# The order of row tiles inside a pair of heads, in a three-layer block kernel on one Trainium2 core

## The chip, the core and the metric

The kernel runs on one core of one Trainium2 chip. The metric is the device time of one execution in microseconds. Three runs were made of the kernel before: median 2072.43 us (2072.26 to 2073.07).

## The reference, cut to what matters

The reference is a network of two blocks on 512 tokens of width 1024. The first block has two layers. Each layer normalizes its input, projects it, runs three attentions side by side, gates each result, and projects the three back. The second block has a recurrent branch and a dilated attention; the change does not touch its order. The attentions of the first block all go over queries in blocks of 128 and see the keys up to the end of the query's block:

```python
for i in range(seq // Q_BLOCK):            # 4 blocks of 128 queries
    q0, q1 = i * Q_BLOCK, (i + 1) * Q_BLOCK
    s = jnp.einsum('bhcqd,bhckd->bhcqk', q[:, :, :, q0:q1], k[:, :, :, :q1]) * scale
...
    z = jnp.einsum('bhqd,bhkd->bhqk', q[:, :, q0:q1], k[:, :, :q1]) * scale
    log_keep = jnp.where(strict, jax.nn.log_sigmoid(-z), 0.0)
    log_rest = lax.cumsum(log_keep, axis=3, reverse=True) - log_keep
```

- **diff**: 4 heads, each with two score maps; two softmaxes, the second is subtracted with a factor, then the values and a norm per row.
- **sb** (stick breaking): 8 heads; a sigmoid, and a running product of one minus the sigmoid from the last key to the first.
- **fox** (forgetting): 8 heads; a softmax with a learned decay in the scores.

So the query block i needs a row of i + 1 key blocks of 128: one, two, three or four. The blocks do not depend on each other.

## The kernel before, in words

`plan()` (L50) writes one list of steps, and each engine (TensorE or PE, ScalarE or ACT, VectorE or DVE, GpSimd or POOL, and the DMA queue of SyncE or SP) walks through that list and issues its own part of every step. Nothing is reordered at run time: each engine works its instructions in order and waits on semaphores.

**Projections.** All weights stream in as 274 blocks of 512 KB through a ring of four. ACT copies a block to a rounded high part (`high`, L791, issued two blocks ahead), POOL subtracts to get the low part (L565), and PE makes three products for each (L582 to L587). A block runs over four tiles of 128; in the attentions it is split into two halves of two tiles, twelve products of 512 columns each.

**Attentions.** An attention takes 16 units of work: unit n is pair of heads n // 4 (in diff: the two maps of a head) and row tile i = n % 4. Its row has i + 1 key blocks (`geometry`, L446). There are 19 steps (`attention`, L86), each in two parts, and they overlap three units: in step n

- PE makes the scores of unit n (`scores`, L662; lines L673 to L682) for two maps into the banks S0 and S1, turns the weights of unit n - 1 by transposes (`turn`, L687, L695) and multiplies the turned weights of unit n - 2 by the values (`values`, L699, lines L713, L715, L719). Both maps of a unit are turned into the one bank BT, the second map in part 1, after ACT's copy (L959) and DVE's subtraction of the low part (L1327) have freed the bank. In diff there is one map to turn, and one copy by ACT (L961).
- ACT copies the turned weights, then softens unit n (`soften`, L927): exponentials (L946) in diff and fox, four sigmoids (L939, L940) in sb.
- DVE finds the maxima of unit n (L1291), subtracts, writes the outputs of unit n - 2 (`outputs`, L1335, lines L1344 to L1356), and in sb makes the sticks (`stick`, L1271: a scan L1278 and a product L1279 for each map). In diff it scales and combines the two maps (L1310 to L1316); the combine L1316 frees the bank S1 for the second scores of the next unit.

When the four units of a pair are done, PE turns the pair's outputs (`heads_turn`, L724, line L730), also into BT, DVE gates them (L1372), ACT copies (L982) and DVE subtracts (L1376). The steps in which that happens are a table:

```python
HEADS_AT = {"diff": (10, 13, 16, 18), "sb": (11, 13, 16, 18), "fox": (12, 14, 16, 18), "dil": (8, 13, 17, 18)}
```

**Weaving.** `weave` (L65) puts half blocks of projections between the parts of the steps, so that PE has work while ACT and DVE soften. In diff there are 16 half blocks up to step 10 and 8 over the rest; in sb 16 up to part 1 of step 7, 8 up to step 11, and then one half block before each step and none before its part 1; in fox 16 and 8 in the same way up to step 11, and after the scores of step 11 none: the tail of fox has no projection to go between its units. Just ahead of the steps 5 of diff and 11 of sb and fox ACT drains the gate's projection and loads two tables for it (L875, L898).

Of the kernel before, what the change touches and what calls it, by code (L numbers as in the profile page):

```python
# [258 lines left out]
def build(nc, x, wstream, w_ff, f_bias, lam_vec, subln, gains, post_gains, masks, ident_in, sel_in, rope1, positions,  # L259
# [186 lines left out]
    def geometry(kind, a, i):  # L446

        first = max(i - 1, 0) if kind == "dil" and a == 0 else 0
        return first, i + 1 - first

    def mask_of(kind, a, i, kb):
# [4 lines left out]
            return ("mod4", "mod16")[a - 1] + ("d" if kb == i else "")  # L456
        return {"diff": "chunk", "sb": "strict", "fox": "causal"}[kind] if kb == i else None

    def p_slot(kind, n, a):
        return (n % 2) * (3 if kind == "dil" else 2) + a  # L460

# [70 lines left out]
    with nc.Block() as block:  # L532
# [44 lines left out]
        def _(pe):  # L577
# [82 lines left out]
                    tr.then_inc(filled(("rope", gi, j)), 1)  # L660

            def scores(l, kind, n):  # L662
                p, i = n // 4, n % 4
                for a in unit_maps(kind):
                    first, nb = geometry(kind, a, i)
                    if earlier(("S", l, kind, n, a))[1] > 0:
                        pe.wait_ge(*earlier(("S", l, kind, n, a)))
                    to = bank_of(("S", l, kind, n, a))
                    rows, keys = slice(i * P, (i + 1) * P), slice(first * P, (first + nb) * P)
                    if kind == "dil":  # L670
                        pe.matmul(to[:, 0:nb * P], q2[:, a * H2 + p, rows], k2[:, a * H2 + p, keys], start=True, stop=False)  # L671
                    else:
                        pe.matmul(to[:, 0:nb * P], q_dup[:, p, a, rows], k_hl[:, p, a, keys], start=True, stop=False)  # L673
                        pe.matmul(to[:, 0:nb * P], q_low[:, p, a, rows], k_hl[:, p, a, keys], start=False, stop=False)  # L674
                    if kind == "fox":

                        pe.matmul(to[:, 0:nb * P], sel_r[:, 2 * p + a:2 * p + a + 1].broadcast_to([P, P]), ck[:, 0:nb * P],
                                  start=False, stop=False)
                    masked = [kb for kb in range(first, first + nb) if mask_of(kind, a, i, kb)]
                    for kb in masked:  # L680
                        cols = slice((kb - first) * P, (kb - first + 1) * P)
                        mm = pe.matmul(to[:, cols], mask_b[:, len(MASKS), :],  # L682
                                       mask_b[:, MASKS.index(mask_of(kind, a, i, kb)), :],
                                       start=False, stop=(kb == masked[-1]))
                    mm.then_inc(filled(("S", l, kind, n, a)), 1)

            def turn(l, kind, n, a):  # L687

                _, nb = geometry(kind, a, n % 4)
                if earlier(("T", l, kind, n, a))[1] > 0:  # L690
                    pe.wait_ge(*earlier(("T", l, kind, n, a)))
                to = bank_of(("T", l, kind, n, a))
                pe.wait_ge(*drained(("S", l, kind, n, 1 if kind == "diff" else a)))
                for kb in range(nb):
                    tr = pe.transpose(to[:, kb * P:(kb + 1) * P],  # L695
                                      probs[:, p_slot(kind, n, a), kb * P:(kb + 1) * P], ident[:, :])
                tr.then_inc(filled(("T", l, kind, n, a)), 1)

            def values(l, kind, n):  # L699

                p, i = n // 4, n % 4
                if earlier(("O", l, kind, n))[1] > 0:
                    pe.wait_ge(*earlier(("O", l, kind, n)))
                to = bank_of(("O", l, kind, n))
                for a in value_maps(kind):
                    first, nb = geometry(kind, a, i)
                    pe.wait_ge(*drained(("T", l, kind, n, a)))
                    slot = USE["map", l, kind, n, a] % 3
                    for kb in range(nb):
                        keys = slice(kb * P, (kb + 1) * P)  # L710
                        if kind in ("sb", "fox"):
                            v, o = vhl[:, kb, 2 * p + a], to[:, a * P:(a + 1) * P]
                            pe.matmul(o, pt_hl[:, slot, 0, keys], v.rearrange("p h d -> p (h d)"),  # L713
                                      start=(kb == 0), stop=False)
                            mm = pe.matmul(o[:, HD:P], pt_hl[:, slot, 1, keys], v[:, 1, :],  # L715
                                           start=False, stop=(kb == nb - 1))
                            continue
                        v, at_ = (v2, (a * H2 + p) * P) if kind == "dil" else (vv, p * P)
                        mm = pe.matmul(to[:, 0:P], probs_t[:, slot, keys], v[:, first + kb, at_:at_ + P],  # L719
                                       start=(a == 0 and kb == 0),  # L720
                                       stop=(a == value_maps(kind)[-1] and kb == nb - 1))
                    mm.then_inc(s_pv_done, 1)
# [59 lines left out]
        def _(act):  # L782
# [144 lines left out]
            def soften(l, kind, n):  # L927

                par = n % 2
                if n >= 2:  # L930
                    act.wait_ge(*full(("T", l, kind, n - 2, value_maps(kind)[-1])))
                for a in unit_maps(kind):
                    _, nb = geometry(kind, a, n % 4)
                    row = probs[:, p_slot(kind, n, a), 0:nb * P]
                    ps = bank_of(("S", l, kind, n, a))[:, 0:nb * P]
                    if kind == "sb":

                        act.wait_ge(*full(("S", l, kind, n, a)))
                        nc.scalar.activation(row, ps, ACT.Sigmoid)  # L939
                        nc.scalar.activation(ps, ps, ACT.Sigmoid, scale=-1.0).then_inc(s_sticks, 1)  # L940
                        continue
                    if kind != "dil" or a == 0:
                        act.wait_ge(s_rows_max, MARKS["rows_max", (l, kind, n, a)])
                    b = 0 if kind == "dil" else a
                    in_bank = kind == "diff" and a == 1
                    nc.scalar.activation(ps if in_bank else row, ps, ACT.Exp, bias=nmax[:, par, b:b + 1],  # L946
                                         accum_out=sums[:, par, a:a + 1])\
                        .then_inc(s_soft if in_bank else freed(("S", l, kind, n, a)), 1)

            def turned(l, kind, n, a):  # L950

                _, nb = geometry(kind, a, n % 4)
                m = USE["map", l, kind, n, a]
                act.wait_ge(*full(("T", l, kind, n, a)))
                if m > 2:
                    act.wait_ge(s_pv_done, m - 2)
                ps = bank_of(("T", l, kind, n, a))[:, 0:nb * P]
                if kind in ("sb", "fox"):
                    nc.scalar.activation(pt_hl[:, m % 3, 0, 0:nb * P], ps, ACT.Copy).then_inc(s_p_high, 1)  # L959
                    return  # L960
                nc.scalar.activation(probs_t[:, m % 3, 0:nb * P], ps, ACT.Copy).then_inc(freed(("T", l, kind, n, a)), 1)  # L961
# [137 lines left out]
        def _(dve):  # L1099
# [170 lines left out]

            def stick(l, kind, n, a):  # L1271

                _, nb = geometry(kind, a, n % 4)
                row = probs[:, p_slot(kind, n, a), 0:nb * P - 1]
                ps = bank_of(("S", l, kind, n, a))
                back = ps[:, 0:nb * P][:, ::-1]
                dve.wait_ge(s_sticks, MARKS["sticks", (l, kind, n, a)])
                link(nc.vector.tensor_tensor_scan(back, back, zero[:, 0:1].broadcast_to([P, nb * P]), 1.0, ALU.mult, ALU.add))  # L1278
                nc.vector.tensor_tensor(row, ps[:, 1:nb * P], row, ALU.mult).then_inc(freed(("S", l, kind, n, a)), 1)  # L1279

            def maxima(l, kind, n):

                par = n % 2
                for a in unit_maps(kind):
                    _, nb = geometry(kind, a, n % 4)
                    dve.wait_ge(*full(("S", l, kind, n, a)))
                    ps = bank_of(("S", l, kind, n, a))
                    if kind == "dil":
# [8 lines left out]
            def inverses(l, kind, n):  # L1297
# [11 lines left out]
                    return  # L1309
                link(nc.vector.reciprocal(rinv[:, n % 4, 0:2], sums[:, par, 0:2]))  # L1310
                if kind == "diff":
                    _, nb = geometry(kind, 0, n % 4)
                    r0, r1 = probs[:, p_slot(kind, n, 0), 0:nb * P], bank_of(("S", l, kind, n, 1))[:, 0:nb * P]
                    link(nc.vector.tensor_tensor(rinv[:, n % 4, 1:2], rinv[:, n % 4, 1:2], lam[:, 4:5], ALU.mult))
                    link(nc.vector.tensor_scalar(r0, r0, rinv[:, n % 4, 0:1], None, ALU.mult))
# [2 lines left out]

            def turned(l, kind, n, a):

                _, nb = geometry(kind, a, n % 4)
                m = USE["map", l, kind, n, a]
                ps = bank_of(("T", l, kind, n, a))[:, 0:nb * P]
                done = freed(("T", l, kind, n, a))
# [9 lines left out]

            def outputs(l, kind, n):  # L1335

                p, i = n // 4, n % 4
                dve.wait_ge(s_pv_done, USE["map", l, kind, n, value_maps(kind)[-1]] + 1)
                dst = y_tok[:, p, i, :]
                o = bank[BO]  # L1340
# [292 lines left out]
```

## Time and profile before

| what | value |
|---|---|
| median of 3 runs | 2072.43 us (2072.26 to 2073.07) |
| the profiled execution's own time | 2071.82 us |
| its span, from the first to the last instruction | 2069.9 us |
| mean granted clock of TensorE | 0.968 |
| busy: PE, PEld (weight loads) | 1942.2 us (94%), 1598.2 us (77%) |
| busy: ACT, DVE, POOL | 888.1 us (43%), 764.2 us (37%), 660.3 us (32%) |
| HBM read | 155.97 MB, 78 GB/s over the span |

The time of an execution is its span and some 2 us around it. Busy shares are means over the whole span; what a change inside the attentions does has to be read in their stretches. A line of the profile names the engine, the operation, what it writes and reads, and after a bar the busy time, the mean duration of one and the idle time of the engine just before, with who ended it. A clock of 1.00 is 2.4 GHz, one of 0.50 is 1.2 GHz. In the first layer the diff attention lies at 97 to 206 us of the span, sb at 212 to 355, fox at 383 to 510; the second layer is the same some 532 us later.

### The profile page before, as it was taken

To read this page: it belongs to the slowest core of one execution; us is meant where nothing else is said; L and a number is where in the kernel's file an instruction comes from. 1 tells how busy PE (TensorE), PEld (TensorE's weight loads), DVE (VectorE), ACT (ScalarE), POOL (GpSimd) and SP (SyncE) were. 2 spreads that over 40 slices of the span, in tenths; PEclk is the share of its full clock that TensorE was granted. 3 is DMA by queue.
4 is the path that set the end of the run, shared out by engine and by line. 5 is a ranking of instruction groups with operands and counts; after the bars stand their busy time and mean duration, and the time that the engine had idled before them with its cause. 6 is when DMAs were issued, how large, how long until landed. Compare 5 with 4: busy or idle time off the path is not lost.

```text
span 2069.9 us, 25679 instructions
## 1 busy us (share of the span) xinstructions
PE 1942.2 (94%) x9552; PEld 1598.2 (77%) x9552; DVE 764.2 (37%) x1393; ACT 888.1 (43%) x1743; POOL 660.3 (32%) x278
## 2 busy tenths in 40 slices
PE   8998998998899899799889989999999999999998
PEld 6876877877777778687777768888778878888886
DVE  3444555334443455534441682100252431111102
ACT  4555464344455555444443462323353343332222
POOL 2421321321233223132123343444302424444442
PEclk9999999998899999899979999999999999999999
DMA  4211211211322121121143122222201232232322
GB/s 148 91 64 49 64 60 42 84 59 55 119 81 75 49 72 62 41 82 52 41 147 97 61 92 82 92 92 92 86 7 42 101 122 92 92 102 92 102 92 92
DMA packets 44572, 163.80 MB, mean 79 GB/s; under 512 B 6192, under 2 KB 6448, under 8 KB 43824
## 3 DMA queue, kind: packets, MB, share of 16 engines
q1 hardware_dynamic: 42640, 148.65, 22.2%
q10 hardware_dynamic: 1824, 13.63, 1.7%
q8 instruction: 77, 1.26, 0.3%
q14 instruction: 31, 0.25, 0.0%
HBM read 155.97 MB, written 6.29 MB: 78 GB/s over the span
## 4 chain that ended last, share of the span: by engine, by line
PE 79%; DVE 11%; ACT 7%; issue 3%; DMA 0%; POOL 0%; DVEq 0%; ACTq 0%; POOLq 0%; SPq 0%
PE bank L582 11%; PE bank L583 11%; PE bank L584 11%; PE bank L585 10%; PE bank L586 10%; PE bank L587 10%; PE bank L695 3%; PE bank L713 2%; PE bank L673 1%; PE bank L719 1%; ACT probs L946 1%; PE bank L674 1%; PE bank L671 1%; PE bank L635 1%; PE bank L715 1%
## 5 line engine op out<-in xcount | busy, mean ns | idle before, releaser
L565 POOL TENSOR_TENSOR w_hl<-w_raw,w_hl 128x1024 fp32r<-128x1024 f32 x274 | 660.1, 2414 | 1385.4 <-ACT w_hl L796 1384.8
L796 ACT ACTIVATE w_hl<-w_raw 128x1024 fp32r<-128x1024 f32 x274 | 287.6, 1059 | 352.1 <-DMA w_raw<-wstream 351.6
L582 PE MATMUL bank<-act_hl,w_hl 128*128 128x512 f32 x1056 | 431.9, 409 | 4.3 <-DVE act_hl L1139 2.1
L583 PE MATMUL bank<-act_hl,w_hl 128*128 128x512 f32 x1056 | 416.8, 395 | 0.0
L584 PE MATMUL bank<-act_hl,w_hl 128*128 128x512 f32 x1056 | 416.7, 395 | 0.0
L585 PE MATMUL bank<-w_hl,act_hl 128*128 128x512 f32 x672 | 264.7, 394 | 3.4 <-POOL w_hl L565 2.3
L587 PE MATMUL bank<-w_hl,act_hl 128*128 128x512 f32 x672 | 262.2, 390 | 0.0
L586 PE MATMUL bank<-w_hl,act_hl 128*128 128x512 f32 x672 | 262.0, 390 | 0.0
L582 PEld LDWEIGHTS bank<-act_hl,w_hl 128*128 128x128 f32 x1056 | 202.7, 192 | 48.7 <-issue 5.2
L584 PEld LDWEIGHTS bank<-act_hl,w_hl 128*128 128x128 f32 x1056 | 201.3, 191 | 43.9
L583 PEld LDWEIGHTS bank<-act_hl,w_hl 128*128 128x128 f32 x1056 | 202.5, 192 | 41.0 <-issue 2.2
L959 ACT ACTIVATE pt_hl<-bank 128x128 fp32r<-128x128 f32 (+3 forms) x128 | 56.1, 439 | 238.4 <-PE bank L695 238.2
L585 PEld LDWEIGHTS bank<-w_hl,act_hl 128*128 128x128 f32 x672 | 126.6, 188 | 29.4 <-issue 2.5
L587 PEld LDWEIGHTS bank<-w_hl,act_hl 128*128 128x128 f32 x672 | 126.5, 188 | 26.8
L586 PEld LDWEIGHTS bank<-w_hl,act_hl 128*128 128x128 f32 x672 | 126.7, 189 | 25.6
L1327 DVE TENSOR_TENSOR pt_hl<-bank,pt_hl 128x128 fp32r<-128x128 f32 (+3 forms) x128 | 62.7, 490 | 157.2 <-ACT pt_hl L959 156.0
L695 PE MATMUL bank<-ident,probs 128*128 128x128 f32 x508 | 93.3, 288 | 22.2 <-DVE pt_hl L1327 19.5
L1291 DVE TENSOR_REDUCE nmax<-bank 128x1 f32<-128x128 f32 (+3 forms) x128 | 60.5, 489 | 104.5 <-PE bank L682 102.9
L673 PE MATMUL bank<-k_hl,q_dup 128*128 128x128 f32 (+1 forms) x192 | 69.6, 363 | 18.1 <-DVE probs L1316 18.1
L695 PEld LDWEIGHTS bank<-ident,probs 128*128 128x128 f32 x508 | 59.8, 146 | 31.8 <-DVE pt_hl L1327 24.2
L1221 DVE TENSOR_TENSOR probs<-bank,probs 128x512 f32<-128x512 f32 x22 | 15.1, 688 | 186.7 <-PE bank L584 186.7
L585 PE MATMUL bank<-w_hl,y_hl 128*128 128x512 f32 x192 | 78.9, 411 | 4.7 <-DVE q_low L1235 4.7
(216 smaller groups left out, 2911.1 us busy)
## 6 DMA issues: line engine op xcount, KB each, us to landing
w_raw<-wstream SPq DMA_DIRECT2D x274, 512.0 KB, 3.5
x_spill<-x_res ACTq DMA_DIRECT2D x2, 2048.0 KB, 6.9
x_res<-x_spill ACTq DMA_DIRECT2D x2, 2048.0 KB, 8.1
x_res<-x SPq DMA_DIRECT2D x4, 512.0 KB, 5.2
g_post<-post_gains ACTq DMA_DIRECT2D x4, 512.0 KB, 3.4
x_res<-x ACTq DMA_DIRECT2D x1, 2048.0 KB, 7.7
out<-x_res SPq DMA_DIRECT2D x4, 512.0 KB, 2.6
probs<-w_gates ACTq DMA_DIRECT2D x1, 1024.0 KB, 9.7
```

The costliest lines, as they stand in the source:

```text
L565: nc.gpsimd.tensor_tensor(w_hl[:, slot, 1].rearrange("p c n -> p (c n)"), w_raw[:, slot, :], w_hl[:, slot, 0].rearrange("p c n -> p (c n)" ...
L582: pe.matmul(out_ap, wh, ah, start=start, stop=False)
L583: pe.matmul(out_ap, wh, al, start=False, stop=False)
L584: return pe.matmul(out_ap, wl, ah, start=False, stop=stop)
L585: pe.matmul(out_ap, ah, wh, start=start, stop=False)
L586: pe.matmul(out_ap, ah, wl, start=False, stop=False)
L587: return pe.matmul(out_ap, al, wh, start=False, stop=stop)
L673: pe.matmul(to[:, 0:nb * P], q_dup[:, p, a, rows], k_hl[:, p, a, keys], start=True, stop=False)
L695: tr = pe.transpose(to[:, kb * P:(kb + 1) * P], probs[:, p_slot(kind, n, a), kb * P:(kb + 1) * P], ident[:, :])
L796: nc.scalar.activation(w_hl[:, b % RING, 0].rearrange("p c n -> p (c n)"), w_raw[:, b % RING, :], ACT.Copy).then_inc(s_high_done, 1)
L1291: nc.vector.tensor_reduce(nmax[:, par, a:a + 1], ps[:, 0:nb * P], AX.X, ALU.max, negate=True)\
L1327: nc.vector.tensor_tensor(pt_hl[:, m % 3, 1, 0:nb * P], ps, pt_hl[:, m % 3, 0, 0:nb * P].bitcast(f32), ALU.subtract).then_inc(done, 1)
```

## The change

In the first block's attentions the row tile of unit n becomes 3 - n % 4: the units of a pair go from the row of four key blocks to that of one. The dilated attention (dil) keeps its order. The steps, the projections between them, the banks and the semaphores' counts stay; only the row number that each engine computes from n is another, at all places where the first block uses it.

```diff
+    def row_tile(kind, n):
+
+        return n % 4 if kind == "dil" else 3 - n % 4
...
             def scores(l, kind, n):
-                p, i = n // 4, n % 4
+                p, i = n // 4, row_tile(kind, n)
...
             def turn(l, kind, n, a):
 
-                _, nb = geometry(kind, a, n % 4)
+                _, nb = geometry(kind, a, row_tile(kind, n))
...
             def values(l, kind, n):
 
-                p, i = n // 4, n % 4
+                p, i = n // 4, row_tile(kind, n)
...
             def outputs(l, kind, n):
 
-                p, i = n // 4, n % 4
+                p, i = n // 4, row_tile(kind, n)
```

The other six places (`soften`, ACT's `turned`, `stick`, `maxima`, `inverses`, DVE's `turned`) replace `n % 4` by `row_tile(kind, n)` in the call of `geometry`, as `turn` does.

## Rows read from the trace of the kernel before

**Rows 1.** The page's part 4: the chain that ended last, share by engine.
```profile
PE 79%; DVE 11%; ACT 7%; issue 3%; DMA 0%; POOL 0%; DVEq 0%; ACTq 0%; POOLq 0%; SPq 0%
```
**Rows 2.** Stretches: us, busy of PE, PEld, DVE, ACT, POOL, clock, DMA share, GB/s.
```profile
300.17:346.05 45.88, 34.50 (x195) 28.21 (x194) 24.98 (x43) 17.16 (x38) 7.15 (x3) 0.92 0.11 35
473.93:510.31 36.38, 27.86 (x168) 23.62 (x166) 20.60 (x47) 15.06 (x39) 0.00 (x0) 0.80 0.05 15
1006.40:1042.78 36.38, 27.85 (x168) 23.62 (x166) 20.61 (x47) 15.05 (x39) 0.00 (x0) 0.80 0.04 15
```
**Rows 3.** PE by line: diff 96.99:212.35 (first), sb 300.17:346.05 (two), fox 473.93:510.31 (two).
```profile
L673 PE MATMUL bank<-k_hl,q_dup 128*128 128x128 f32 (+3 forms) x33 | 12.0, 365 | 9.1 <-DVE probs L1316 9.1
...
L695 PE MATMUL bank<-ident,probs 128*128 128x128 f32 x34 | 6.1, 285 | 3.1 <-DVE pt_hl L1327 3.1
L730 PE MATMUL bank<-ident,y_tok 128*128 128x128 f32 x10 | 2.4, 372 | 8.2 <-DVE pt_hl L1327 8.2
...
L695 PE MATMUL bank<-ident,probs 128*128 128x128 f32 x34 | 7.1, 323 | 3.7 <-DVE pt_hl L1327 3.7
L730 PE MATMUL bank<-ident,y_tok 128*128 128x128 f32 x16 | 3.5, 359 | 4.8 <-DVE pt_hl L1327 3.8 <-DVE y_tok L1356 1.0
```
**Rows 4.** VectorE by line and form: the sticks of four key blocks and of one.
```profile
L1278 DVE TENSOR_TENSOR_SCAN bank<-bank,zero 128x512 f32<-128x512 f32 x16 | 19.6, 1226 | 0.5
L1279 DVE TENSOR_TENSOR probs<-bank,probs 128x511 f32<-128x511 f32 x16 | 11.1, 691 | 0.6
...
L1278 DVE TENSOR_TENSOR_SCAN bank<-bank,zero 128x128 f32<-128x128 f32 x16 | 6.8, 423 | 4.2 <-ACT bank L940 4.2
L1279 DVE TENSOR_TENSOR probs<-bank,probs 128x127 f32<-128x127 f32 x16 | 4.7, 291 | 0.6
```
**Rows 5.** Stretches: fox scores of units 11 and 12, values of 11, a half block.
```profile
473.93:475.45 1.52, 1.52 (x9) 0.89 (x7) 0.49 (x1) 1.50 (x4) 0.00 (x0) 1.00 0.25 27
477.91:478.85 0.94, 0.94 (x11) 0.92 (x9) 0.43 (x2) 0.77 (x3) 0.00 (x0) 1.00 0.00 0
485.04:486.87 1.83, 1.83 (x17) 1.83 (x17) 1.23 (x3) 0.72 (x3) 0.00 (x0) 1.00 0.00 0
315.57:318.39 2.82, 2.82 (x15) 2.34 (x14) 1.72 (x5) 1.55 (x2) 0.91 (x1) 1.00 0.05 19
```
**Rows 6.** Timeline: start, us, instruction [idle before]: head turns of sb, steps 11 and 13.
```profile
307.66 0.43 PE L730 MATMUL bank<-ident,y_tok 128*128 128x128 f32 x1 [4.16 <-DVE pt_hl L1327]
...
323.88 0.33 PE L730 MATMUL bank<-ident,y_tok 128*128 128x128 f32 x1 [2.68 <-DVE pt_hl L1327]
```
**Rows 7.** Timeline of the fox tail: second turn of unit 11, the four head turns.
```profile
481.40 0.66 PE L695 MATMUL bank<-ident,probs 128*128 128x128 f32 x4 [0.15 <-DVE pt_hl L1327]
482.09 0.60 ACT L959 ACTIVATE pt_hl<-bank 128x512 fp32r<-128x512 f32 x1 [0.77 <-PE bank L695]
482.72 0.69 DVE L1327 TENSOR_TENSOR pt_hl<-bank,pt_hl 128x512 fp32r<-128x512 f32 x1 [0.68 <-ACT pt_hl L959]
483.47 0.66 PE L730 MATMUL bank<-ident,y_tok 128*128 128x128 f32 x4 [1.41 <-DVE pt_hl L1327]
484.22 0.69 DVE L1372 SCALAR_TENSOR_TENSOR y_tmp<-bank,gate 128x512 f32<-128x512 f32 x1 [0.73 <-DVE rinv L1310]
486.33 0.76 DVE L1291 TENSOR_REDUCE nmax<-bank 128x1 f32<-128x256 f32 x2
...
491.54 0.33 PE L730 MATMUL bank<-ident,y_tok 128*128 128x128 f32 x1 [0.96 <-DVE pt_hl L1327]
...
504.19 0.47 PE L730 MATMUL bank<-ident,y_tok 128*128 128x128 f32 x1 [1.41 <-DVE pt_hl L1327]
...
509.56 0.45 PE L730 MATMUL bank<-ident,y_tok 128*128 128x128 f32 x1 [1.01 <-DVE y_tok L1356]
```
**Rows 8.** Stretches: granted clock behind the sb head turn of step 11; end of fox.
```profile
307.75:311.16 3.41, 3.41 (x11) 2.82 (x12) 1.38 (x2) 0.63 (x1) 0.00 (x0) 0.50 0.00 0
...
498.89:512.55 13.66, 11.23 (x49) 10.28 (x47) 5.38 (x10) 2.96 (x5) 0.00 (x0) 0.50 0.02 3
```

More of the change, by code:

```diff
@@ L932, in soften @@
                 for a in unit_maps(kind):
-                    _, nb = geometry(kind, a, n % 4)
+                    _, nb = geometry(kind, a, row_tile(kind, n))
                     row = probs[:, p_slot(kind, n, a), 0:nb * P]
@@ L950, in turned @@
             def turned(l, kind, n, a):
-                _, nb = geometry(kind, a, n % 4)
+                _, nb = geometry(kind, a, row_tile(kind, n))
                 m = USE["map", l, kind, n, a]
@@ L1271, in stick @@
             def stick(l, kind, n, a):
-                _, nb = geometry(kind, a, n % 4)
+                _, nb = geometry(kind, a, row_tile(kind, n))
                 row = probs[:, p_slot(kind, n, a), 0:nb * P - 1]
@@ L1284, in maxima @@
                 for a in unit_maps(kind):
-                    _, nb = geometry(kind, a, n % 4)
+                    _, nb = geometry(kind, a, row_tile(kind, n))
                     dve.wait_ge(*full(("S", l, kind, n, a)))
@@ L1311, in inverses @@
                 if kind == "diff":
-                    _, nb = geometry(kind, 0, n % 4)
+                    _, nb = geometry(kind, 0, row_tile(kind, n))
                     r0, r1 = probs[:, p_slot(kind, n, 0), 0:nb * P], bank_of(("S", l, kind, n, 1))[:, 0:nb * P]
@@ L1319, in turned @@
             def turned(l, kind, n, a):
-                _, nb = geometry(kind, a, n % 4)
+                _, nb = geometry(kind, a, row_tile(kind, n))
                 m = USE["map", l, kind, n, a]
```

## The prediction

> **What bounds the kernel now.** I read the chain of waits first: 79% of it lies on TensorE, 11% on VectorE, 7% on ScalarE [rows 1]. So TensorE sets the time, except where it waits inside the attentions. Next the stretches by engine: in the first layer TensorE is busy 34.50 of 45.88 us in the later half of the sb attention, and 27.86 of 36.38 us in the tail of the fox attention, where no projection blocks are left to weave in; the second layer's tail repeats this to 0.01 us [rows 2]. Then TensorE's idle time by line: 9.1 us in the diff attention, all before the scores (L673), released by VectorE's combine L1316; 3.1 + 8.2 us in the later sb; 3.7 + 4.8 us in the fox tail, before the turns (L695, L730), released by the subtraction L1327 [rows 3]. A shift of units can only change such stalls, and the clock that they leave behind: the granted clock is 0.50 (1.2 GHz) after several of them, for 13.66 us at the end of fox [rows 8]. Busy work is the same set of instructions in both orders.
>
> **What the change does.** Units of 1, 2, 3, 4 key blocks per pair now come as 4, 3, 2, 1. In the cycle each unit has other neighbours, and, what counts more, each fixed step (the head turns at steps 10 to 18, the table loads, the uncovered steps) meets a unit of another length. No instruction is added. No projection block, DMA issue, POOL subtraction or ScalarE weight copy moves in the order of steps; a longer unit in front of a weight copy delays it by a microsecond at most, behind a lead of two blocks of about 5.6 us (a half block takes 2.82 us [rows 5]): costed at nothing. Without that lead the price would be that microsecond per block.
>
> **Prices by length.** Four blocks against one: scores 1.52 against 0.94 us, the value products of four blocks 1.83, so 0.46 a block [rows 5]; the scan 1.23 against 0.42 and the product behind it 0.69 against 0.29 [rows 4], so the sticks of a unit (two maps) cost VectorE 3.84 against 1.43. A turn of four blocks returns its bank after 2.07 us: turn at 481.40, copy at 482.09, subtraction at 482.72, next turn at 483.47 [rows 7]. For one block I take 1.05: copy and subtraction pass 0.3 each, as the one-block product does [rows 4], and 0.4 lies before the copy.
>
> **sb, per layer.** At step 11 the first head turn waits 4.16 us [rows 6]: its bank is freed by a subtraction queued behind the sticks of unit 11. That unit goes from four blocks to one: 2.4 off the sticks, 0.6 off the sigmoids before them, while TensorE comes 0.8 sooner to the turn: -2.2. At step 13 unit 12 (turned) goes from one to four blocks and unit 13 (sticks) from two to three; the head turn's 2.68 [rows 6] becomes 3.65, and the turn before it, free now, waits 1.2: +2.2. Unit 12's long sticks hold the score bank until 14.5 us into the stretch, where TensorE asks at 13.2: +1.3. Steps 14 to 16 end on unit 15, four blocks now, one then: of 4.0 us of stalls (rest of the two sb groups: 3.1 + 8.2 - 4.2 - 2.7 - 0.4 of steps 11 and 12) 1.0 stays: -3.0. The small waits of step 12 and of the gate's bank before step 11: -0.8. **Sum -2.5.**
>
> **diff, per layer.** The next scores need the bank that this unit's combine frees. A pass over a row grows 0.4 from one block to four [rows 4]; the chain holds two exponentials, a scaling and a combine in series, and the scores, so it grows 1.8; the previous unit's copy before it adds up to 0.65. Cover is the projection between two units: one half block in most steps, two early on, none between 13 and 14. Behind units 4, 9, 12, 13 the chain becomes longer (four, three, four, three blocks for one, two, one, two): +0.5, +1.0, +1.2, +1.7; the last is the step with no half block to cover it. Behind 6, 10, 11, 14, 15 it becomes shorter: -0.65, -0.25, -1.1, -0.85, -0.7. **Sum +0.85.**
>
> **fox, per layer.** At step 7 the turn behind the drain of the keys waits 2.9 (the drain keeps its length): -0.35 for shorter maxima. In the tail more long units lie ahead of the uncovered part: it begins 2.8 us later (scores 0.6, eight turned blocks 0.8, three value blocks 1.4), with that much less left. From the first scores of step 11, at 473.93, head turns now start at 483.47, 491.54, 504.19, 509.56 [rows 7], and the tail ends 0.75 after: 36.4 [rows 2]. The same count in the new order, at full clock: the first at 7.9 (unit 11's turns loop in 1.05); VectorE and ScalarE are then held by the head's gating from 484.22 to 486.33, 2.1 us [rows 7], and now a four-block unit's turn waits behind it, so unit 12's second turn starts at 12.6, the second head turn at 18.4, the third at 26.1, the fourth at 29.7 (VectorE's head work again), the output blocks at 30.1. The stalls do not shrink in this part, and the clock will fall as it does now; taking 1.2 GHz from the second head turn on adds 2.6 (scores of 15, values of 13 to 15, which are then longer than the loops). 32.7 - 36.4 + 2.8 = -0.9, and the output blocks lose 0.5 more to a low clock than now. **Sum -0.7**; ends: -3.8 with the clock never down, +2.5 with it down from unit 12 on.
>
> **Clock.** 3.41 us at 1.2 GHz [rows 8] hold 1.7 us of work at 2.4 GHz. Rows 8 show one such stretch behind the 4.16 stall. Bounds for diff and sb together: from -2.5 a layer (two stretches fewer, the fox side as above) to +1.7 (one more). I take -1.3, nearer the gain, since the total of stalls falls.
>
> Per layer 0.85 - 2.5 - 0.7 - 1.3 = -3.65; two layers -7.3. The profiled execution took 2071.82 us, so 2064.5; the median of the runs is 0.6 above it: **2065.1 us**.
>
> **Rivals.** (1) *The stalls only move.* Every bank is asked for by the same units, and every pair holds all four lengths; what step 11 gains step 13 loses. For it: the diff sum and the tail, where I find no shrinkage at full clock. Against: the end of sb and of fox, where the last unit's chain is bare and goes from four blocks to one. Price: -2.5 falls to about -0.5 a layer, the clock term to 0: 0.85 - 0.5 - 0.7 = -0.35 a layer, 2071.7. The Trainium skill, "Perfetto Trace Analysis", section "Identifying Performance Opportunities", holds that a bubble that repeats on the engine that should be saturated can mean too few buffers in SBUF or PSUM. By that, the single turn bank is the cause and no order helps, which is this rival; the release of nearly all waits of [rows 3] in sb and fox by L1327 agrees with it.
> (2) *Slower: the clock.* Between the head turns of the fox tail and after the 3.7 us stalls at diff 13 and sb 13 TensorE has little but short turns; the granted clock stays at 0.50 from unit 12 to the output blocks (+3.2 against my term) and each of the two other places pays a further 1.7 stretch (+3.4 with the 1.3 that I took as gain gone: +4.7). Per layer -3.65 + 7.9 = +4.25; 2080.9. It decides from where more than two extra low stretches a layer (3.65 / 1.7) appear. Against: sb loses two of its own low stretches' causes.
> (3) *Better:* the clock stays up in the tail: -3.8 instead of -0.7 and -2.5 instead of -1.3, 2056.5.
> That the change does not do what it says I leave out: scores, masks, turns, values and outputs all go through the same row number, and a head turn waits for the pair's last unit whichever row it is.
>
> **Chances.** Forecast 0.48, better 0.10, moved 0.27, slower 0.15. About 0.2% (4.1 us) is what a measurement of this kernel tells from no change. The forecast and the better case are faster by more than that: 0.58; the moved case gives 0.27 the same; 0.15 slower. Range: 2056 takes the better case; upwards 2077 takes in the moved case and the mild half of the clock's; faster cases alone would be 2056 to 2068.
>
> **What would show it.** The head turn of sb step 11 waiting about 2 us in place of 4.16, that of step 13 about 3.7 in place of 2.68, that of step 16 under 1; L1327's idle on L695 and L730 in the later sb down by 2 to 3 us; L673's idle in diff up by about 1; a fox tail near 33 us; the fox tail's granted clock no higher than 0.8. Wrong would be: sb idle unchanged (rival 1), or more than two added stretches at 0.50 in each layer (rival 2), or any difference in the dil attention or outside the first block.

## The result, and the profile after

The kernel after takes 2059.97 us (median of 4 runs, 2055.37 to 2060.71) against 2072.4 us before in the same session (2072.26 to 2073.07): ratio 0.9928, interval 0.9913 to 0.9943, so 0.7% faster. The profiled execution took 2059.62 us with a span of 2057.7 us, 12.2 us less than before. The prediction said 2065.1 us, range 2056 to 2077: the sign is right, the gain came out 5 us larger, and the value lies in the range. But two of its four terms, diff and fox, have the wrong sign: that the value lies in the range is in part luck. Line numbers of the kernel after are 4 above those of before (the subtraction L1327 is L1331, the head turn L730 is L734).

The chain of the page, against [rows 1]: TensorE 2 points more, VectorE and ScalarE a point less each.

```profile
PE 81%; DVE 10%; ACT 6%; issue 3%; DMA 0%; POOL 0%; DVEq 0%; ACTq 0%; POOLq 0%; SPq 0%
```

Now the first layer in three stretches, from the first scores of one attention to those of the next (diff, sb), and from the first scores of fox to its last head turn. Columns as in [rows 2]; a number in brackets counts instructions. Before:

```profile
96.99:212.34 115.35, 102.39 (x533) 83.71 (x532) 52.23 (x132) 62.83 (x182) 27.93 (x12) 0.97 0.17 57
212.34:382.53 170.19, 158.19 (x833) 130.82 (x832) 85.51 (x149) 81.93 (x157) 50.20 (x21) 0.97 0.19 62
382.53:509.56 127.03, 115.63 (x645) 96.91 (x644) 57.46 (x134) 54.01 (x128) 26.35 (x11) 0.93 0.16 50
```

After:

```profile
98.31:212.70 114.39, 103.70 (x533) 84.61 (x532) 52.60 (x132) 63.42 (x182) 27.90 (x12) 0.96 0.18 57
212.70:375.81 163.11, 154.85 (x833) 128.37 (x832) 84.95 (x148) 81.25 (x157) 50.18 (x21) 0.98 0.20 65
375.81:504.20 128.39, 118.07 (x645) 99.76 (x644) 57.24 (x134) 54.72 (x128) 26.36 (x11) 0.89 0.15 50
```

The instructions are the same in number, so two subtractions tell all. The stretch less its busy time is TensorE's idle time; a change of the busy time is what the clock and the overlap of neighbouring products did to the same work.

| stage, per layer | stretch | of it idle | of it busy |
|---|---|---|---|
| diff | -0.96 | -2.27 | +1.31 |
| sb | -7.08 | -3.74 | -3.34 |
| fox | +1.36 | -1.08 | +2.44 |
| sum | -6.68 | -7.09 | +0.41 |

The second layer repeats the stretches: 114.10, 163.12 and 128.39 us against 115.05, 170.19 and 127.05, again -6.68. Twice that is -13.36; the diff attention starts 1.32 us later (98.31 against 96.99, ahead of all that the change touches), and the parts between and behind the stages are 0.16 us shorter: -12.2. So **sb makes the gain**, diff adds a little, fox takes back a fifth of it.

The sb attention, TensorE's waits of steps 11 to 18 (start, duration, instruction, idle before in brackets), against [rows 6]:

```profile
306.99 0.66 PE L734 MATMUL bank<-ident,y_tok 128*128 128x128 f32 x4 [1.90 <-DVE pt_hl L1331]
316.81 0.44 PE L677 MATMUL bank<-k_hl,q_dup 128*128 128x384 f32 x1 [0.96 <-DVE probs L1283]
319.36 1.09 PE L699 MATMUL bank<-ident,probs 128*128 128x128 f32 x4 [1.04 <-DVE pt_hl L1331]
323.21 1.11 PE L734 MATMUL bank<-ident,y_tok 128*128 128x128 f32 x4 [2.76 <-DVE pt_hl L1331]
340.73 0.66 PE L734 MATMUL bank<-ident,y_tok 128*128 128x128 f32 x4 [0.69 <-DVE pt_hl L1331]
```

The head turn of step 11 waits 1.90 us in place of 4.16, that of step 13 2.76 in place of 2.68, with a turn of 1.04 and scores of 0.96 ahead of it that did not wait before; steps 14 to 16 keep 0.69 of 3.97 (0.64, 0.36, 1.41, 0.15 and 1.41 in the trace before). The fox tail, its clock, and the one stretch at 1.2 GHz that sb has left:

```profile
468.65:504.96 36.31, 28.50 (x148) 25.11 (x146) 18.59 (x47) 14.19 (x39) 0.00 (x0) 0.61 0.05 15
...
473.02:486.67 13.65, 12.17 (x53) 10.13 (x51) 8.09 (x20) 4.86 (x14) 0.00 (x0) 0.50 0.00 0
490.09:507.16 17.07, 12.94 (x55) 11.74 (x56) 7.95 (x21) 4.49 (x12) 0.00 (x0) 0.50 0.01 2
319.43:326.26 6.83, 4.07 (x14) 3.19 (x15) 4.86 (x8) 1.93 (x4) 0.00 (x0) 0.50 0.00 0
```

The tail is as long as before (36.38 in [rows 2]), though less work is left in it, and its mean clock is 0.61 in place of 0.80: it now lies at 1.2 GHz from 4.4 us after its start on, but for 3.4 us, where before the clock stayed at 2.4 GHz for the first 18 us ([rows 8] is the end of it; 3.41 us at 492.07 came ahead).

### The profile page after: what moved, and what is told of

It reads as the page before. It is cut to its first block, busy times and chain, and to the rows that moved or that the text cites. A ratio compares the mean times of both kernels' runs of the same rounds, so it can differ in the third digit from the quotient of the medians.

```text
span 2057.7 us, 25679 instructions
## 1 busy us (share of the span) xinstructions
PE 1945.6 (95%) x9552; PEld 1602.4 (78%) x9552; DVE 763.3 (37%) x1393; ACT 888.6 (43%) x1743; POOL 660.2 (32%) x278
## 4 chain that ended last, share of the span: by engine, by line
PE 81%; DVE 10%; ACT 6%; issue 3%; DMA 0%; POOL 0%; DVEq 0%; ACTq 0%; POOLq 0%; SPq 0%
PE bank L586 11%; PE bank L588 11%; PE bank L587 11%; PE bank L589 10%; PE bank L591 10%; PE bank L590 10%; PE bank L699 3%; PE bank L717 2%; PE bank L677 2%; PE bank L723 2%; PE bank L678 1%; ACT q_dup L912 1%; PE bank L719 1%; PE bank L675 1%; PE bank L639 1%
## 5 line engine op out<-in xcount | busy, mean ns | idle before, releaser
L963 ACT ACTIVATE pt_hl<-bank 128x512 fp32r<-128x512 f32 (+3 forms) x128 | 56.1, 438 | 236.0 <-PE bank L699 235.7
L1331 DVE TENSOR_TENSOR pt_hl<-bank,pt_hl 128x512 fp32r<-128x512 f32 (+3 forms) x128 | 62.5, 488 | 145.7 <-ACT pt_hl L963 145.0
L1295 DVE TENSOR_REDUCE nmax<-bank 128x1 f32<-128x512 f32 (+3 forms) x128 | 60.1, 488 | 107.0 <-PE bank L686 105.5
L677 PE MATMUL bank<-k_hl,q_dup 128*128 128x512 f32 (+1 forms) x192 | 71.4, 373 | 16.7 <-DVE probs L1320 14.7
L717 PE MATMUL bank<-vhl,pt_hl 128*128 128x128 f32 x320 | 83.4, 322 | 0.0
```

The source lines that it names most:

```text
L1331: nc.vector.tensor_tensor(pt_hl[:, m % 3, 1, 0:nb * P], ps, pt_hl[:, m % 3, 0, 0:nb * P].bitcast(f32), ALU.subtract).then_inc(done, 1)
```

## The experiments

**One attention at a time.** Two theories stood against each other. By the first the three stages' differences belong to their own orders, and add. By the second the stages are tied by the clock, so that a gain in one changes another's length. Each kernel changes one line of the kernel after:

```diff
-        return n % 4 if kind == "dil" else 3 - n % 4
+        return 3 - n % 4 if kind == "sb" else n % 4
```

> Only the sb attention takes its units from four blocks to one; diff and fox keep the order of before. Theory (the gain lies in sb): by the two traces sb, from its first scores to those of fox, went from 170.2 to 163.1 us in each layer, so two layers give -14.2 us, about 2058 us, below the changed kernel's 2060. Rival (the stages hang together: what sb gains comes from the short last unit of diff ahead of it, or is a shift of the clock's low stretches): less than half of that, 2065 us or more. Stalls of the head turns at steps 11, 13, 16 of sb: 1.9, 2.8, 0.7 us by the theory.

Measured: 2070.69 us (2067.82 to 2075.34), ratio 0.9986 (0.9977 to 0.9996). sb keeps most of its gain (164.51 and 165.14 us in the two layers, against 170.19), but the total gains 2.5 us on the 2073.21 of before, where twice sb's 7.1 would be 14. In the profile sb gives 10.7 and fox, whose order is the old one here, takes 9.9 (132.51 and 131.44). First the stretch of low clock, then the tail that it lies in, from the first scores of step 11 to the last head turn (35.63 us before):

```profile
471.19:512.15 40.96, 34.66 (x143) 30.15 (x144) 19.08 (x44) 12.75 (x32) 0.33 (x1) 0.50 0.02 4
465.92:508.32 42.40, 35.08 (x164) 30.33 (x162) 20.77 (x47) 15.47 (x39) 0.00 (x0) 0.56 0.04 13
```

Nearly the whole tail runs at 1.2 GHz: 42.40 us for instructions that took 35.63. The record's theory for this run (2058 us) failed and its rival (2065 or more) came. That speaks for the second theory. With `kind == "diff"`:

> Only the diff attention takes the new order. Theory: the stretch from diff's first scores to sb's goes from 115.4 to 114.4 us a layer, so -1.9 us, 2070.5 us. Rival (the prediction's stall sum of +0.85 a layer without the clock's share): +1.7 us, 2074 us.

Measured: 2077.84 us (2070.98 to 2082.4), ratio 1.0016 (1.0003 to 1.0029). diff gains as in the kernel after (114.33 and 114.27 us). The second layer's fox tail, in the old order and behind an sb in the old order, again takes 42.4 us, while the first layer's takes 35.24:

```profile
1008.58:1050.97 42.39, 35.07 (x163) 30.32 (x162) 20.77 (x47) 15.49 (x39) 0.00 (x0) 0.56 0.04 13
```

So sb's new order is not needed for a long fox tail: the old tail has longer and shorter forms, and which of them comes depends on more than its own order. It is not fixed by the program either. The nine runs differ by 11 us, and with them the granted clock of the whole: 0.966 at 2070.98 and 2071.74 us, 0.964 at 2076.18, 0.959 or 0.960 in the six from 2076.73 up. The profile is of the run of 2082.4 us. Neither of the two forecasts on record (2070.5 and 2074) was met. With `kind == "fox"`:

> Only the fox attention takes the new order. Theory: from fox's first scores to its last head turn 127.0 goes to 128.4 us a layer, so +2.7 us, 2075 us. Rival (the prediction: -0.7 a layer): 2071 us. With the clock down for a shorter time than in the changed kernel it would be below 2070.

Measured: 2075.02 us (2072.45 to 2076.15), ratio 1.0004 (0.9995 to 1.0014). fox takes 126.22 and 126.60 us against 127.03: -0.8 and -0.45, by the prediction's count -0.7. The tail of the new order, which took 35.56 us in the kernel after, takes 31.81 here:

```profile
479.47:511.28 31.81, 22.09 (x144) 19.37 (x142) 18.54 (x47) 14.17 (x39) 0.00 (x0) 0.80 0.06 17
498.32:515.39 17.07, 13.02 (x55) 11.54 (x54) 8.12 (x19) 5.65 (x13) 0.61 (x1) 0.50 0.08 15
```

The low stretch begins 18.9 us into the tail, near the second head turn (497.73), where the prediction had put it; in the kernel after it begins 4.4 us in. The total does not show the gain: the start is 2.3 us longer (diff begins at 99.31) and the end 1.7 us (496.57 us from step 18 of the dilated attention on, against 494.89), both outside the change. That the total met the theory on record for this run (2075) is luck: the theory had fox itself longer by 1.4 us a layer.

With `kind in ("diff", "sb")`, fox as before:

> diff and sb take the new order, fox keeps the old one. Theory (the stages add): -14.2 - 1.9 = -16.1 us, 2056 us, the fastest of the four and some 3 us below the changed kernel. Rival (the fox tail's loss came from the shift in time, not from its order): no better than the changed kernel, 2060 us.

Measured: 2070.42 us (2067.84 to 2074.59), ratio 0.9987 (0.9977 to 0.9996). diff 113.65 and 112.71, sb 163.14 and 164.89, and the old fox tail 37.78 and 41.06 us. Over both layers the first two stages gain 16.4 us, fox gives back 8.1 (129.41 and 132.73), and the parts outside these three take 5.5. The new fox order, worth half a microsecond a layer alone, is worth 10 us in this company (2070.42 against 2060): 5.4 of it in fox, because its tail does not come in the long form, and the most of the rest in parts that no order touches. Both forecasts on record for this run (2056, or 2060) were missed. The kernel after once more, beside the next three:

> The changed kernel once more, beside the others of this call. The single stages in runs of their own gave much less than the changed kernel did (sb alone -2.5 us of an expected -14). Theory A (the sb gain is real and the fox tail of the old order gives most of it back, by a clock that stays down; the new order's tail stands it): again 2057 to 2062 us. Theory B (the changed kernel's -12 was luck of one stay on a chip, since where the clock falls varies): 2064 to 2071 us.

Measured: 2060.19 us (2058.35 to 2060.78), ratio 0.9938 (0.9922 to 0.9955), stages within 0.3 us of those above. The first layer's tail falls to 1.2 GHz at the same places as above. In the second layer the clock is up from 1002.21 to 1009.04, where above it was up from 1012.33 to 1015.74, and the tail is as long all the same (35.81 and 35.57).

**The tail's clock held.** If the clock is what ties the stages, then with it held the stages must add, and the fox orders must show what they are worth themselves. So idle time in fox's tail is filled with products that nothing reads (33 a layer, into bank 3, which is free once the gate's projection is drained; the code waits for that first):

```diff
+            def fill(count):
+                for _ in range(count):
+                    pe.matmul(bank[3][:, :], act_hl[:, 0, 0, 0:P], act_hl[:, 0, 0, :], start=True, stop=True)
...
+                        if kind == "fox" and n == 16:
+                            fill(3)
...
+                            if kind == "fox" and n == 11:
+                                pe.wait_ge(*drained(("dense", group("g", l=l, kind="fox")["index"], 3)))
+                            if kind == "fox" and n >= 11:
+                                fill(2)
...
+                            if kind == "fox":
+                                fill(6 if n == 18 else 4)
```

The first stands before the first turn of step 16, the second before the second turns of steps 11 to 16, the third before the head turns. In the kernel after:

> The changed kernel, and in the fox tail 33 products of 512 columns a layer on TensorE, into a bank that nothing reads, just ahead of its waits (two before each second turn, four before a head turn, six before the last, three before unit 15's first). They add nothing to the result. Theory (the fox tail is long because of the clock): the granted clock stays at 1.0 in the tail, which goes from 35.6 to some 31 us a layer: -9 us against the changed kernel, 2051 us. Rival (the tail is bound by the turns' loops, whatever the clock): the 33 products, 7.5 us at full clock, are hidden at best in part, the tail is 36 us or longer, 2060 to 2068.

In the kernel before (all three orders old):

> The order of before in all three attentions, with the same 33 products in the fox tail. Theory: with the clock up the old tail, 35.2 to 42.4 us in the runs so far, is 30 us (36.4 less the 7.2 that its stretches at 1.2 GHz cost): -11 us, 2062 us. Rival: 36 us or longer, 2073 or more.

With diff and sb new, and fox old:

> New order in diff and sb, old order in fox, with the products in the fox tail. Theory: the 7.1 us a layer that sb gains now stay, because the clock does not fall in the tail: 2046 to 2050 us, and a fox tail of 30 us. Rival (sb's gain cannot be kept): 2060 or more.

| kernel with fill | median (range) | ratio (interval) |
|---|---|---|
| all three new | 2051.98 (2050.3 to 2053.76) | 0.9902 (0.9885 to 0.9918) |
| all three old | 2062.52 (2060.99 to 2064.81) | 0.9952 (0.9936 to 0.9969) |
| diff and sb new, fox old | **2046.54** (2045.48 to 2047.17) | 0.9872 (0.9856 to 0.9889) |

The three totals came as the theories on record had them. The head turns of fox in the new order, first layer, whose step 11 begins at 469.43 (lines lie 13 further here: L1331 is L1344):

```profile
477.32 0.63 PE L734 MATMUL bank<-ident,y_tok 128*128 128x128 f32 x4
488.21 0.66 PE L734 MATMUL bank<-ident,y_tok 128*128 128x128 f32 x4 [0.25 <-DVE pt_hl L1344]
495.90 0.60 PE L734 MATMUL bank<-ident,y_tok 128*128 128x128 f32 x4
499.56 0.63 PE L734 MATMUL bank<-ident,y_tok 128*128 128x128 f32 x4 [1.22 <-DVE y_tok L1373]
```

They come at 7.9, 18.8, 26.5 and 30.1 us: the prediction's count for a full clock was 7.9, 18.4, 26.1 and 29.7. In the old order, in the third kernel, the tail up to the last fill:

```profile
468.24:498.93 30.69, 27.85 (x190) 22.14 (x189) 19.00 (x45) 15.27 (x39) 0.00 (x0) 1.00 0.05 18
```

The clock is 1.00, and the last head turn follows at 500.46, so 32.2 us into it (expected 30), in both layers and in every kernel with the old fox and the fill, within 0.05 us. The whole of fox up to that turn takes 123.9 us in either layer there, with 3.41 us at 0.50 ahead of the tail; the new order 123.0 and 125.7 (the second with one stretch of 6.83 us at 0.50). Without any such stretch in fox there are the new order here, in the first layer, and the old order in the last kernel of this section, which has the same fox as the third (both layers; the second gives 122.32):

```profile
376.60:499.56 122.96, 116.30 (x679) 96.21 (x677) 57.20 (x134) 54.61 (x128) 26.36 (x11) 1.00 0.17 52
381.83:504.16 122.33, 116.61 (x679) 96.23 (x677) 57.17 (x134) 54.16 (x128) 26.32 (x11) 1.00 0.16 52
```

**At a held clock the new order of fox gains nothing**; in these rows it is 0.6 us longer. The kernel with it ends 5.4 us behind the third in the total (3.9 between the profiled executions, 0.9 of it in fox, 1.8 in sb of the first layer, the rest in parts that are the same in both). And now diff and sb add: -16.0 us between the second and the third kernel, where the stages' differences (diff -0.91 and -0.78, sb -8.32 and -7.46) sum to -17.5. The same two orders without the fill had given 2.8 (2070.42 against 2073.21). They add to within 1.5 us (2.3 between the profiled executions, which differ by 15.2). The third kernel has the best median of all: 13.4 us under the kernel after, 26 under the one before.

**Which part of sb.** The prediction let step 13 give back what step 11 gains. A theory from that: the third pair's reversal (units 8 to 11) brings the gain, and the fourth pair's (12 to 15) the loss at step 13 and the gain at the end. On the best kernel, for sb only `8 <= n < 12` reversed:

> As the kernel of the run before (new order in diff, old in fox, the products in the fox tail: 2046.5 us), but in sb only the third pair (units 8 to 11) goes from four blocks to one; the fourth keeps one to four. Theory by the prediction's sums (sb's gain lies in the head turn of step 11, behind the sticks of unit 11, while the fourth pair's reversal gives at step 13 what it gains at the end): about as fast as the whole reversal, 2045 to 2050 us; head turn of step 11 waits 1.9, that of step 13 about 2.7. Rival (the gain lies in the short last unit): the stalls of steps 14 to 16 stay, 2053 us or more.

Only `n >= 12` reversed:

> The same, but in sb only the fourth pair (units 12 to 15) is reversed; the third ends on the four-block unit 11, so the head turn of step 11 waits over 4 us as before. Theory: most of sb's gain is gone, 2055 to 2061 us (all of sb in the old order would be 2046.5 + 14 = 2060). Rival (the short last unit carries the gain): 2047 to 2051 us.

Measured: 2055.28 us (2046.45 to 2056.71), ratio 0.9901 (0.9882 to 0.9921), and 2052.71 us (2051.45 to 2055.36), ratio 0.9900 (0.9885 to 0.9914). Both theories missed. The first kernel took the 2053 us or more of its rival in three of four runs, the second lies between its theory (2055 or more) and its rival (2051 or less). The waits of the first, the larger ones:

```profile
306.63 1.12 PE L734 MATMUL bank<-ident,y_tok 128*128 128x128 f32 x4 [1.90 <-DVE pt_hl L1344]
...
321.67 0.66 PE L734 MATMUL bank<-ident,y_tok 128*128 128x128 f32 x4 [2.53 <-DVE pt_hl L1344]
...
339.31 0.66 PE L699 MATMUL bank<-ident,probs 128*128 128x128 f32 x4 [1.42 <-DVE pt_hl L1344]
...
343.45 1.11 PE L734 MATMUL bank<-ident,y_tok 128*128 128x128 f32 x4 [1.41 <-DVE pt_hl L1344]
```

And of the second:

```profile
308.25 1.11 PE L734 MATMUL bank<-ident,y_tok 128*128 128x128 f32 x4 [4.16 <-DVE pt_hl L1344]
...
328.04 1.12 PE L734 MATMUL bank<-ident,y_tok 128*128 128x128 f32 x4 [3.55 <-DVE pt_hl L1344]
346.73 0.66 PE L734 MATMUL bank<-ident,y_tok 128*128 128x128 f32 x4 [0.69 <-DVE pt_hl L1344]
```

The waits stand where the steps said: unit 11 sets that of step 11 (1.90 or 4.16), unit 15 the end (0.69 or 2.83 in two). But the stages, first layer of each:

```profile
212.68:380.44 167.76, 159.02 (x834) 131.67 (x832) 84.95 (x148) 81.20 (x157) 50.13 (x21) 0.96 0.20 63
```

```profile
213.08:381.83 168.75, 158.38 (x833) 130.86 (x832) 85.15 (x148) 80.97 (x157) 50.14 (x21) 0.96 0.20 63
```

Against 170.19 the first gains 2.4 us (3.8 in the second layer), the other 1.4 (1.6), and both together 7.1. The idle time is 8.74 and 10.37 us, against 12.00 before and 8.26 after: the halves save 3.26 and 1.63, which is more than both together (3.74). The busy time is 159.02 and 158.38 against 158.19 before and 154.85 after: no gain by either half, 3.3 us by both. The theory that the fourth pair loses at step 13 what it gains at the end is out, since that half alone is a gain. Where the busy part went, the stretches at 0.50 in sb show, first those of the third pair's kernel, then of the fourth pair's:

```profile
305.80:312.62 6.82, 5.99 (x16) 4.89 (x17) 2.13 (x5) 0.63 (x1) 0.00 (x0) 0.50 0.00 0
322.87:326.28 3.41, 3.41 (x10) 2.63 (x9) 0.88 (x2) 0.63 (x1) 0.00 (x0) 0.50 0.00 0
343.35:346.76 3.41, 3.31 (x10) 2.83 (x11) 1.43 (x3) 1.43 (x2) 0.00 (x0) 0.50 0.00 0
...
306.30:313.13 6.83, 4.88 (x14) 4.01 (x15) 3.24 (x5) 0.63 (x1) 0.00 (x0) 0.50 0.01 2
326.78:333.61 6.83, 5.57 (x15) 4.55 (x16) 2.56 (x5) 0.63 (x1) 0.00 (x0) 0.50 0.00 0
```

They hold 12.7 and 10.5 us of work, against 9.9 before (three stretches, at 307.75, 324.81 and 345.29) and 4.07 after. Less half of that, sb's busy time is 152.7 and 153.2 us, against 153.2 before and 152.8 after. So nearly half of sb's gain is the granted clock alone, and in these runs it came only with both halves. Why the clock falls less often with both, no run shows.

## Why the prediction was right, and where it was wrong

**sb (predicted -2.5 and a share of the clock; measured -3.74 idle, -3.34 busy).** Right place and right mechanism: step 11 -2.26 (predicted -2.2), steps 14 to 16 -3.28 (-3.0), score bank +0.96 (+1.3). Step 13 was mis-sized: +1.12 (1.04 + 2.76 - 2.68), predicted +2.2. Its head turn grew by 0.08, not to 3.65, behind a turn that waited 1.04 (predicted 1.2). With the fourth pair alone reversed that turn does not wait, and the head turn waits 3.55. So the two waits share one delay: what TensorE waits at the turn it no longer waits at the head turn (1.04 + 2.76 = 3.80 against 3.55), and the prediction had added the full length of both. The small waits went (0.36 and 0.22 at two turns, 0.61 at the gate's bank; together -1.19, predicted -0.8), and two on the low parts of the queries came anew (0.35 and 0.55): -2.26 - 3.28 + 0.96 + 1.12 - 1.19 + 0.90 = -3.75, the idle time of the table.

**diff (predicted +0.85; measured -2.27 idle, +1.31 busy): this step failed, sign and all.** Three of the waits before, those behind units 11, 13 and 14:

```profile
171.26 0.47 PE L673 MATMUL bank<-k_hl,q_dup 128*128 128x128 f32 x1 [2.53 <-DVE probs L1316]
...
181.75 0.44 PE L673 MATMUL bank<-k_hl,q_dup 128*128 128x384 f32 x1 [1.99 <-DVE probs L1316]
...
188.37 0.79 PE L673 MATMUL bank<-k_hl,q_dup 128*128 128x512 f32 x1 [2.04 <-DVE probs L1316]
```

The waits after, all of the scores but one:

```profile
109.84 0.39 PE L677 MATMUL bank<-k_hl,q_dup 128*128 128x256 f32 x1 [0.33 <-DVE probs L1320]
130.51 0.45 PE L677 MATMUL bank<-k_hl,q_dup 128*128 128x384 f32 x1 [1.61 <-DVE probs L1320]
...
162.17 0.39 PE L677 MATMUL bank<-k_hl,q_dup 128*128 128x256 f32 x1 [1.24 <-DVE probs L1320]
172.56 0.50 PE L677 MATMUL bank<-k_hl,q_dup 128*128 128x512 f32 x1 [0.47 <-DVE probs L1320]
178.24 0.44 PE L677 MATMUL bank<-k_hl,q_dup 128*128 128x384 f32 x1 [1.15 <-DVE probs L1320]
180.06 0.66 PE L734 MATMUL bank<-ident,y_tok 128*128 128x128 f32 x4 [0.46 <-ACT probs L965]
183.84 0.58 PE L677 MATMUL bank<-k_hl,q_dup 128*128 128x256 f32 x1 [2.64 <-DVE probs L1320]
```

A wait is what is left of the chain behind a unit when its cover is done. Both can be read off the traces, from the end of the unit's scores on TensorE: the chain up to the end of its combine, the cover up to the end of the next unit's first scores.

| behind unit | predicted | chain | cover | wait |
|---|---|---|---|---|
| 4 | +0.5 | 5.43, after 5.29 | 4.16, after 3.73 | 1.32, after 1.61 |
| 6 | -0.65 | 4.42, after 4.23 | 3.74, after 4.22 | 0.74, after under 0.1 |
| 9 | +1.0 | 4.59, after 4.92 | 4.18, after 3.74 | 0.47, after 1.24 |
| 11 | -1.1 | 6.31, after 4.80 | 3.84, after 4.38 | 2.53, after 0.47 |
| 12 | +1.2 | 4.75, after 4.83 | 5.45, after 3.73 | none, after 1.15 |
| 13 | +1.7 | 3.80, after 4.85 | 1.87, after 2.27 | 1.99, after 2.64 |
| 14 | -0.85 | 5.88, after 5.09 | 3.89, after 6.61 | 2.04, after none |

Each wait went the way that was predicted (so did that of the turn behind unit 15, from 0.99 to 0.10), but the step that failed is the sum of the chains. Behind 4 and 9, which were to cost 1.5 us by longer chains, the chains changed by -0.14 and +0.33; the waits grew because the cover shrank by 0.43 and 0.44. Behind 12 the trace before has part of the cover at 0.50 (from 171.21 on, for 3.41 us). In the kernel with sb alone, whose diff has the old order, the first layer has it at full clock, with a chain of 4.24 us and a cover of 4.17: against that the chain grew by 0.6 us of the predicted 1.2, and the cover shrank by 0.4. Behind 11 the chain shrank by 1.5 us, more than predicted, and the cover grew by 0.5. The prediction counted projections as the only cover ("the projection between two units"), but the turn of the unit before, the values of the one before that and the first scores of the next unit change their length with the order too. At unit 14 the chain went by the count (-0.79) and the clock did the rest: the values of unit 12 are four blocks in place of one, and they and most of the half block behind them ran at 0.50 (from 182.89 on, for 6.83 us). Before:

```profile
182.69 0.39 PE L719 MATMUL bank<-vv,probs 128*128 128x128 f32 x2
```

After:

```profile
185.21 1.91 PE L723 MATMUL bank<-vv,probs 128*128 128x128 f32 x8
```

The old order shows what the clock alone does there. In the kernel with sb alone TensorE waits 0.62 us at this place in the first layer, where the clock is 0.50 from 181.05 to 184.47, and 2.01 us in the second, where it is not:

```profile
187.47 0.50 PE L677 MATMUL bank<-k_hl,q_dup 128*128 128x512 f32 x1 [0.62 <-DVE probs L1320]
```

So part of diff's idle time turned into busy time at half the clock. No run has the new diff with the clock up at this place, so how much of the -2.27 is the order's own stays open.

**Clock in diff and sb (predicted -1.3; measured +1.31 - 3.34 = -2.0).** The size was near, for a sum of two opposite parts. (The prediction's own bound does not follow from its price: two stretches fewer at 1.7 us each are -3.4, not -2.5.) Rows bear out the price: sb in the first layer had three stretches of 3.41 us at 0.50, at 307.75, 324.81 and 345.29, that held 3.41 + 3.41 + 3.06 us of work; after, one of 6.83 us holds 4.07. At half the clock, half of the difference is what it costs: 2.9 of the 3.34 us.

**fox (predicted -0.7; measured +1.36): the forecast of the clock failed here.** The work as such went by the count: step 7's wait from 2.89 to 2.52 us (predicted -0.35), head turns at a held clock within 0.4 us of the count, fox alone -0.8 and -0.45. But in the kernel after the clock was down from within the scores of unit 12 on, which is the condition of the upper bound (+2.5) and the place that rival 2 named. Of that rival's two other places, diff got one more stretch of 3.41 us (10.24 us at 0.50 against 6.83, price 1.3), and sb 13 has 6.83 us in place of 3.41 but two other stretches of sb went, so the whole went the other way. The lower bound, too, was of the right size: at a held clock fox took 122.96 us in the first layer, 4.07 under before (predicted -3.8); but the old order gains as much from the same clock: 3.2 in the third kernel with fill, 4.7 in the last, where the clock does not fall in fox at all. The output blocks lost nothing more: 2.2 us of them lie at 0.50, as before.

**The sum.** -3.74 - 2.27 - 2.03 + 1.36 = -6.68 a layer, against -3.65: too small a gain by 3.1 from diff, 1.2 from sb and 0.7 from the clock, and too large a one by 2.1 in fox. Had fox come as forecast, the time would be 2055.9 us, just below the range. Rival 1, stalls that only move, is out for sb: its idle time fell by 3.74 us a layer with the same single turn bank. The Trainium skill ("Perfetto Trace Analysis", "Identifying Performance Opportunities") says only that such a repeated gap can mean too few buffers; that then no order helps was the prediction's own inference, and it fails here, as the order alone took away a third of sb's idle time. Whether a second turn bank would take the rest, no run shows. For fox at a held clock the rival holds. Rival 3's condition, a clock that stays up in the tail, was not met in the kernel after; with the fill it nearly was, at 2051.98 against that rival's 2056.5.

**The signs.** Of those that the prediction named, three came: the head turn of sb step 11 at 1.90 us, that of step 16 at 0.69, and a tail clock of 0.61, no higher than 0.8. Step 13 (2.76, not 3.7), the turns' idle time in the later sb (from 11.3 to 6.4 us, not 2 to 3 less), the idle time ahead of the scores in diff (from 9.1 to 7.5, not up) and a tail near 33 us (36.3) did not. And one of its signs of being wrong half came. From diff to the end of fox the stretches at 0.50 sum to 47.8 us in either layer, against 37.5 and 40.9 before: three more of 3.41 us in the first layer, two in the second, and the kernel is faster all the same.

**What stays open.** Why the tail's clock falls 4 us into it in one kernel and 19 us in another, with the same instructions in the tail, these runs do not settle. They show that it is nearly the same in two profiles of the kernel after, that it is another after an earlier stage has been shifted, and that one program can have more than one form (diff alone). One run of the kernel after (2055.37) and one of the third pair alone (2046.45) lie well below their others; their mean granted clock is higher (0.970 against 0.963, and 0.981 against 0.975 or 0.976), but in which stage is open.

## What to carry to other kernels

When an order is changed, write down for each wait both the chain that it waits for and the work that covers it: in a pipeline over several units both change, and the wait hangs on the difference. A gain in one stage of a kernel whose clock falls now and then is not a gain of the whole until the total shows it; a stage that waits on short chains can turn the same instructions into 35 or 42 us. Where such a tail has nothing else to do, products that nothing reads are worth a try before its order is.

## What was not expected of the hardware

The tail of fox, the same instructions within an order, took 35.24 to 42.40 us in the old order and 31.81 to 35.81 in the new, by where the clock went to 1.2 GHz. Adding 33 products of 512 columns a layer made the program shorter by 8.2 us (2060.19 to 2051.98), by 10.4 us (2072.95 to 2062.52) and by 23.9 us (2070.42 to 2046.54), in the three mixes of orders (the last pair from two sessions). And parts that the change does not touch moved with it by one to two microseconds: the first diff scores came at 96.99 us before, at 98.31 after, and at 96.62 to 100.20 in the experiments, and the last stretch took 494.89 to 496.73.
